# Sums into the residual in four steps over five units, weight sums one unit ahead of a pair, and the final norm's weights fetched at the last broad group's end

**Profiler page.** One profiled execution on the slowest core, in us unless ns is written; L12 is line 12 of the kernel. 1 busy time (PEld: TensorE's weight loads), 2 busy tenths in 40 slices (PEclk: granted clock), 3 DMA queues, 4 the chain that ended last, 5 costly groups with the idle time before them and its releaser, 6 DMA issues.

```text
span 1287.9 us, 14833 instructions
## 1 busy us (share of the span) xinstructions
PE 1256.0 (98%) x5576; PEld 1038.3 (81%) x5576; DVE 960.1 (75%) x1057; ACT 668.8 (52%) x808; POOL 138.1 (11%) x239
## 2 busy tenths in 40 slices
PE   9999999999999999989999999999999999999797
PEld 7888888888888888868877878787788877888676
DVE  6676567546776676668899787898878997787774
ACT  6654345444555344446565445564456644456443
POOL 0122001004211111100101000110001100010100
PEclk9999999999999999999999999999999999999899
DMA  9698856756977778776767655776567765665751
GB/s 331 244 304 266 259 181 217 224 189 204 285 240 212 239 275 264 245 227 238 249 219 258 213 182 191 255 254 213 180 208 256 229 231 186 210 211 216 266 193 66
DMA packets 83143, 293.91 MB, mean 228 GB/s; under 512 B 11320, under 2 KB 12416, under 8 KB 82432
## 3 DMA queue, kind: packets, MB, share of 16 engines
q1 hardware_dynamic: 67536, 243.04, 56.7%
q0 software_dynamic: 14528, 48.00, 12.3%
q10 hardware_dynamic: 1008, 1.92, 0.4%
HBM read 269.45 MB, written 23.47 MB: 227 GB/s over the span
## 4 chain that ended last, share of the span: by engine, by line
PE 74%; DVE 12%; DMA 7%; issue 3%; ACT 2%; POOL 1%; DVEq 0%; SPq 0%; ACTq 0%; POOLq 0%
PE bank L727 42%; PE bank L773 10%; PE bank L775 10%; PE bank L774 10%; DVE hl L1305 4%; DMA turned<-turn_rows 3%; DMA turn_rows<-blocks 3%; DMA raw<-weights 1%; ACT hl L1034 1%; DVE blocks L1545 1%; POOL turned L628 1%; DVE resid L1377 1%; DVE hid L1374 1%; DVE u_hl L1565 1%; PE bank L916 1%
## 5 line engine op out<-in xcount | busy, mean ns | idle before, releaser
L1305 DVE TENSOR_TENSOR hl<-raw,hl 128x1024 fp32r<-128x1024 f32 x327 | 397.3, 1232 | 194.0 <-ACT hl L1034 193.8
L1034 ACT ACTIVATE hl<-raw 128x1024 fp32r<-128x1024 f32 x327 | 341.5, 1056 | 357.9 <-PE bank L727 214.2
L727 PE MATMUL bank<-hl,x_hl 128*128 128x512 f32 (+1 forms) x1536 | 345.1, 385 | 0.0
L727 PEld LDWEIGHTS bank<-hl,x_hl 128*128 128x128 f32 x1536 | 284.0, 188 | 57.1 <-DVE hl L1296 0.8
L1305 DVE TENSOR_TENSOR hl<-raw_more,hl 128x1024 fp32r<-128x1024 f32 x124 | 148.3, 1218 | 39.3 <-ACT hl L1034 39.0
L773 PE MATMUL bank<-hl,hn_hl 128*128 128x512 f32 x432 | 169.1, 391 | 7.2 <-DVE resid L1615 4.8
L775 PE MATMUL bank<-hl,hn_hl 128*128 128x512 f32 x432 | 168.6, 390 | 0.0
L774 PE MATMUL bank<-hl,hn_hl 128*128 128x512 f32 x432 | 168.5, 390 | 0.0
L773 PE MATMUL bank<-hl,u_hl 128*128 128x512 f32 x378 | 149.0, 394 | 16.3 <-DVE hl L1305 10.2
L1034 ACT ACTIVATE hl<-raw_more 128x1024 fp32r<-128x1024 f32 x124 | 126.4, 1050 | 49.2 <-PE bank L775 43.0
L774 PE MATMUL bank<-hl,u_hl 128*128 128x512 f32 x378 | 147.9, 391 | 0.0
(11 more groups left out here) (227 smaller groups left out, 1314.7 us busy)
## 6 DMA issues: line engine op xcount, KB each, us to landing
raw<-weights SPq DMA_DIRECT2D x330, 512.0 KB, 4.5
raw_more<-weights SPq DMA_DIRECT2D x124, 512.0 KB, 4.7
turn_rows<-blocks POOLq DMA_DIRECT2D x34, 512.0 KB, 3.8
turned<-turn_rows POOLq DMA_DIRECT2D x96, 128.0 KB, 4.2
prob_rows<-prob_blocks POOLq DMA_DIRECT2D x8, 384.0 KB, 2.8
prob_t<-prob_rows POOLq DMA_DIRECT2D x32, 96.0 KB, 5.5
turned_h<-turn_rows POOLq DMA_DIRECT2D x20, 128.0 KB, 5.1
x_rows<-x_n POOLq DMA_DIRECT2D x2, 1024.0 KB, 8.6
```

The costliest lines, as they stand in the source:

```text
L727: return nc.tensor.matmul(bank[:, gr.pair + tb, 0:gr.cols], tile[:, k, x_part, tb * P:tb * P + P], w, start=k == 0 and not x_part and not ...
L1034: nc.scalar.activation(hl[:, slot, 0], raw_unit(u), ACT.Copy).then_inc(unit_hi, 1)
L1305: nc.vector.tensor_tensor(hl[:, slot, 1], raw_unit(u), hl[:, slot, 0].bitcast(F32), ALU.subtract).then_inc(unit_split, 1)
```

**Old kernel.**

- time, median of 3 runs: 1287.97 us (1287.66 to 1289.75)
- profiled execution: its time, its span: 1289.77 us, 1287.9 us
- TensorE matmul busy: 1256.0 us, 98%
- VectorE busy: 960.1 us, 75%
- ScalarE busy: 668.8 us, 52%
- one subtraction of a unit's split (VectorE, line 1305): 1.23 us, 327 + 124 times
- mean bandwidth: 228 GB/s
- first, mean and last clock of 40 slices, in tenths: 9, 9, 9 (8 in the one before the last)

**Task.**

```python
def reference(x, attn_norm, w_in, ..., w_out, mlp_norm, w_up, w_down, final_norm):
    ...
        h = h + (g_mla * y_mla + g_fox * y_fox) @ w_out[l]
        hn = rmsnorm(h, mlp_norm[l])
        u = jnp.square(jax.nn.relu(hn @ w_up[l]))      # 256 x 8192
        h = h + u @ w_down[l]                          # 256 x 2048
    return rmsnorm(h, final_norm)
```

**Modification.**

`into_resid` is cut into four steps, done after the splits of units 14, 15, 16 and 18 of the group (18 is the third unit of the next group); `sum_products` is cut into two, after 14 and 15. The weight sums of a pair, which were made in two pieces one and two units ahead of it, are made in one piece at the very end of the iteration of the unit before (in the first `up` group: at the start of the pair's own iteration), and their low parts at the start of the pair's iteration. The load of `gain_rows` is issued behind that of the last unit of the last broad group instead of behind that of its fifth. The multiplications by `gain_rows` move from the totals of the last broad group (after unit 17, counted from its start) to after units 20 and 21.

```diff
...
 DOUBLES = [gr for gr in GROUPS if gr.double]
+DOWN_DOUBLES = sum(gr.name[:4] == "down" for gr in DOUBLES)
...
         if gr.double:
             due[gr.u0 + 14].append(("p1 copied", gr))
-            due[gr.u0 + 14].append(("products summed", gr))
+            steps = (14, 15) if gr.name[:2] == "up" else (14, 15, 16, 18)
+            for step, later in enumerate(steps):
+                due[gr.u0 + later].append(("products summed", (gr, step)))
             due[gr.last + 2].append(("totals", gr))
         if gr.double and gr.name == LAST_DOWN:
             for c in range(2):
                 due[gr.last + 3 + c].append(("chunk squared", Chunk(gr.name, 2 * gr.g + c)))
+                due[gr.last + 5 + c].append(("chunk gained", Chunk(gr.name, 2 * gr.g + c)))
...
+        AHEAD_SUMS = {u for u in SEVEN_AT if u >= DEEP_FROM + DEEP_RING}
...
-                if u == BY[LAST_DOWN, 0].u0 + RING:
+                if u == BY[LAST_DOWN, 0].last:
                     sp.wait_ge(unit_used, BY[LAST_DOWN, 0].u0)
                     sp.dma_start(gain_rows[:], final_gain.partition_broadcast(P)).then_inc(gain_rows_in, 16)
...
             for u in range(N_UNITS):
                 if u in SEVEN_AT:
+                    if u not in AHEAD_SUMS:
+                        two_sums_to_hi(SEVEN_AT[u])
                     third_sum_to_hi(SEVEN_AT[u])
                 unit_to_hi(u)
-                if u + 1 in SEVEN_AT:
-                    two_sums_to_hi(SEVEN_AT[u + 1])
                 after(u)
...
                     elif what == "hidden":
                         hidden_squares(g)
+                if u + 1 in AHEAD_SUMS:
+                    two_sums_to_hi(SEVEN_AT[u + 1])
...
-            def two_sums(u):
...
                 n, b = SEVEN_AT[u], u + 1
                 dve.wait_ge(unit_loaded[RAW_SLOT[u]], RAW_NTH[u] * 16)
@@ -1314,22 +1327,19 @@
                     dve.wait_ge(seven_summed, n)
                 nc.vector.tensor_tensor(wsum[:, 0:2], raw_unit(u)[:, WIDE:].unsqueeze(1).broadcast_to([P, 2, WIDE]),
                                         raw_units(u, 2)[:, :, 0:WIDE], ALU.add).then_inc(wsum_pair, 1)
-
-            def other_sums(u):
...
-                n, b = SEVEN_AT[u], u + 1
                 dve.wait_ge(wsum_pair, n + 1)
                 then_wait(nc.vector.tensor_tensor(wsum[:, 2], wsum[:, 0], raw_unit(b)[:, 0:WIDE], ALU.add))
                 nc.vector.tensor_tensor(raw_unit(u)[:, WIDE:], wsum[:, 2], raw_unit(b)[:, WIDE:],
                                         ALU.add).then_inc(wsum_done, 1)
-                two_or_third_to_lo(n, 0, slice(0, 2))
-
-            def two_or_third_to_lo(n, third, c):
-
-                dve.wait_ge(wsum_rounded, 2 * n + third + 1)
+
+            def weight_sums_to_lo(u):
+
+                n = SEVEN_AT[u]
                 dve.wait_ge(wsum_done, n + 1)
-                nc.vector.tensor_tensor(wsum_lo[:, c], wsum[:, c], wsum_hi[:, c].bitcast(F32),
-                                        ALU.subtract).then_inc(wsum_split, 1)
+                for i, c in enumerate((slice(0, 2), slice(2, 3))):
+                    dve.wait_ge(wsum_rounded, 2 * n + i + 1)
+                    nc.vector.tensor_tensor(wsum_lo[:, c], wsum[:, c], wsum_hi[:, c].bitcast(F32),
+                                            ALU.subtract).then_inc(wsum_split, 1)
...
-            def sum_products(gr):
-
-                dve.wait_ge(p1_copied, gr.n + 1)
-                then_wait(nc.vector.tensor_tensor(hid[:, 0], bank[:, 6], hid[:, 1], ALU.subtract))
+            def sum_products(gr, step):
+
+                if step == 0:
+                    dve.wait_ge(p1_copied, gr.n + 1)
+                    then_wait(nc.vector.tensor_tensor(hid[:, 0], bank[:, 6], hid[:, 1], ALU.subtract))
+                    return
                 then_wait(nc.vector.tensor_tensor(hid[:, 2], hid[:, 0], bank[:, 7], ALU.add))
                 nc.vector.tensor_tensor(hid[:, 3:5], hid[:, 0:3:2],
                                         bank[:, 5].unsqueeze(1).broadcast_to([P, 2, WIDE]),
                                         ALU.add).then_inc(products_summed, 1)
-            def into_resid(gr):
+            def into_resid(gr, step):
                 left, right = chunk(2 * gr.g), chunk(2 * gr.g + 1)
-                dve.wait_ge(p1_copied, gr.n + 1)
-                dve.wait_ge(totals_done, gr.freed[0] - 1)
-                nc.vector.tensor_tensor(resid[:, 0, left], resid[:, 0, left], bank[:, 4], ALU.add)
-                then_wait(nc.vector.tensor_tensor(hid[:, 0], bank[:, 6], hid[:, 1], ALU.subtract))
-                then_wait(nc.vector.tensor_tensor(hid[:, 2], hid[:, 0], bank[:, 7], ALU.add))
-                nc.vector.tensor_tensor(resid[:, 1, left], resid[:, 1, left], hid[:, 2], ALU.subtract)
-                nc.vector.tensor_tensor(hid[:, 3:5], hid[:, 0:3:2], bank[:, 5].unsqueeze(1).broadcast_to([P, 2, WIDE]),
-                                        ALU.add).then_inc(products_summed, 1)
-                dve.wait_ge(products_summed, gr.n + 1)
-                then_wait(nc.vector.tensor_tensor(resid[:, :, right], resid[:, :, right], hid[:, 3:5], ALU.add))
+                if step == 0:
+                    dve.wait_ge(p1_copied, gr.n + 1)
+                    dve.wait_ge(totals_done, gr.freed[0] - 1)
+                    nc.vector.tensor_tensor(resid[:, 0, left], resid[:, 0, left], bank[:, 4], ALU.add)
+                    then_wait(nc.vector.tensor_tensor(hid[:, 0], bank[:, 6], hid[:, 1], ALU.subtract))
+                elif step == 1:
+                    then_wait(nc.vector.tensor_tensor(hid[:, 2], hid[:, 0], bank[:, 7], ALU.add))
+                    then_wait(nc.vector.tensor_tensor(resid[:, 1, left], resid[:, 1, left], hid[:, 2], ALU.subtract))
+                elif step == 2:
+                    nc.vector.tensor_tensor(hid[:, 3:5], hid[:, 0:3:2],
+                                            bank[:, 5].unsqueeze(1).broadcast_to([P, 2, WIDE]),
+                                            ALU.add).then_inc(products_summed, 1)
+                else:
+                    dve.wait_ge(products_summed, gr.n + 1)
+                    dve.wait_ge(totals_done, gr.freed[-1])
+                    nc.vector.tensor_tensor(resid[:, :, right], resid[:, :, right], hid[:, 3:5],
+                                            ALU.add).then_inc(resid_whole, 1)
             def totals_into_resid(gr):
...
                 dve.wait_ge(block_left, 3 * gr.n + 2)
+                if gr.m:
+                    dve.wait_ge(resid_whole, gr.m)
                 nc.vector.tensor_tensor(resid[:, :, left], resid[:, :, left], bank[:, 0:2], ALU.add).then_inc(totals_done, 1)
...
                 nc.vector.tensor_tensor(resid[:, 1, right], resid[:, 1, right], bank[:, 3], ALU.add).then_inc(totals_done, 1)
-                if gr.name == LAST_DOWN:
-                    dve.wait_ge(gain_rows_in, 16)
-                    for c, to in ((left, 1), (right, 3)):
-                        dve.wait_ge(totals_done, gr.freed[to])
-                        nc.vector.tensor_tensor(final[:, :, c], resid[:, :, c],
-                                                gain_rows[:, c].unsqueeze(1).broadcast_to([P, TB, WIDE]),
-                                                ALU.mult).then_inc(gained, 1)
+
+            def gain_chunk(g):
+
+                c = chunk(g)
+                dve.wait_ge(gain_rows_in, 16)
+                if g == 0:
+                    dve.wait_ge(totals_done, BY[LAST_DOWN, 0].freed[1])
+                else:
+                    dve.wait_ge(resid_whole, DOWN_DOUBLES)
+                nc.vector.tensor_tensor(final[:, :, c], resid[:, :, c],
+                                        gain_rows[:, c].unsqueeze(1).broadcast_to([P, TB, WIDE]),
+                                        ALU.mult).then_inc(gained, 1)
...
             for u in range(N_UNITS):
                 if u in SEVEN_AT:
-                    two_or_third_to_lo(SEVEN_AT[u], 1, slice(2, 3))
+                    if u not in AHEAD_SUMS:
+                        weight_sums(u)
+                    weight_sums_to_lo(u)
                 unit_to_lo(u)
                 after(u)
-                if u + 2 in SEVEN_AT:
-                    two_sums(u + 2)
-                if u + 1 in SEVEN_AT:
-                    other_sums(u + 1)
                 for what, g in DUE[u]:
...
                         reciprocal_rms(MLP_NORM)
                     elif what == "products summed":
-                        if g.name[:2] == "up":
-                            sum_products(g)
+                        gr, step = g
+                        if gr.name[:2] == "up":
+                            sum_products(gr, step)
                         else:
-                            into_resid(g)
+                            into_resid(gr, step)
+                    elif what == "chunk gained":
+                        gain_chunk(g.g)
...
+
+                if u + 1 in AHEAD_SUMS:
+                    weight_sums(u + 1)
...
```

(12 more changed lines are left out.)

**Effect.** Faster: a run takes 1.8% less time than it did.

The changed kernel takes 1265.61 us (median of 4 runs, 1264.23 to 1267.19) against 1288.28 us before (1287.66 to 1289.75): ratio 0.982, 95% interval 0.9807 to 0.9834, 22.7 us less. The profiled execution took 1264.23 us, with a span of 1262.3 us against 1287.9 us.

The account below looks back on a forecast made before the run. TensorE, 98% busy, was taken as the limit, so only its waits could be won: 12.6 + 6.1 + 2.0 = 20.7 us as the bound. Less 2 us for new waits, 1287.97 - 18.7 gave about 1269 us, range 1265 to 1277.

Parts of the forecast that it names:

- The short waits: Broad groups: TensorE's ten waits for a unit's split, from the list after unit 14; nearly all 12.6 us to go.
- The long wait: Last broad group: TensorE's 6.1 us wait for hidden values, begun by the final weights' fetch; issuing it later removes it.
- the transposition of the hidden values is queued behind it: Last broad group: VectorE stands until 1189.54 for the sixth unit, with the hidden values' transposition queued behind; 6.1 us wait.
- The clock: After the long stop, about 1212.6 to 1216.9: matmuls take 0.43 us instead of 0.23; ten times 0.2, 2 us won.
- new waits: VectorE's weight sums in a lump of about 2.6 us right before a pair; 2 us allowed against the gain.
- The feared 1.3 us at each of the 30 pairs: Other side: lump and low parts make each pair late, 39 us against 20.7 won, 1306 us; chance of slower 0.04.

**Why the prediction was right in size, and where its reasons were wrong.**

The forecast was 1269 us, in a range of 1265 to 1277 us; measured were 1265.61 us against 1288.28 us before, 0.6 us inside the range. The gain was 22.7 us where 18.7 us were forecast. The main cause is the one forecast: the sums of the products, which VectorE did in one piece (5.1 us where they go into the residual) ahead of the split of the next unit, no longer keep TensorE waiting. With this step alone the kernel took 1277.45 us against 1289.51 us, ratio 0.9907, about half of the whole gain (ratio 0.982).

- **The short waits, 12.6 us in ten, were to go nearly all.** Right: 0.2 us is left, and with the steps alone 1.9 us. Nine of them hung on the undivided sums. The tenth, 1.5 us in the last broad group, hung on VectorE's stand for a load held up by the fetch of the final weights, which the prediction saw and booked only under the long wait; it went with the weight sums moved alone, and with the fetch moved alone.
- **The long wait, 6.1 us in the last broad group, was to go with the fetch of the final weights.** It was for the first half of the hidden values. Right in size: for this half there is no wait left, and 0.7 us came for the other half. Right too in its beginning, the weight stream held up by SyncE's wait ahead of the fetch. Wrong in the step "the transposition of the hidden values is queued behind it" as the way to the wait. The transposition did start late, 7.1 us into the group. But with the weight sums moved alone it started 2.9 us into the group and TensorE still waited 6.0 us; and with only the fetch put back into the changed kernel it started 2.7 us into the group, as after the change, and TensorE waited 5.3 us. What is slow there are the transfers that bring the transposed values to DRAM and back: the weight loads stop for 15 us and then come together, and the store makes GpSimd wait 7.57 us instead of 3.12 us. With the stream held and the fetch left at the group's end, the store's wait was 7.82 us and TensorE's 6.6 us, in a kernel of 1271.26 us (there the fetch ran beside the load back). The order of VectorE's work is not without a part: with the fetch moved alone the store's wait was 3.29 us, the transposition 4.1 us into the group, and 2.5 us of TensorE's wait stayed.
- **The clock was to give 2 us.** Mis-sized as the cost that comes with stops: the same 5576 matmuls took 1256.0 us of busy time before and 1250.6 us after, 5.4 us. Counted in the trace as time above 0.23 us for each matmul, the ten behind the long wait cost 2.3 us, close to the forecast. Left out were the half clock behind the wait at the output projection's border (a first matmul of 0.77 us, five of 0.43 us and one of 0.32 us, 1.6 us too long in all) and the first matmul behind each short wait, which takes 0.50 us instead of 0.23 us, 2.7 us for ten. After the change all that is left of such costs is 1.6 us, so these three give 5.0 of the 5.4 us.
- **No term for the border of the output projection.** This is what the forecast lacked: a wait of 4.8 us became 1.4 us. VectorE made the first weight sums of the MLP ahead of the last sum into the residual and stood 2.26 us for their load; with the weight sums behind it, the sum into the residual came 3.7 us earlier. With the weight sums moved alone, this wait was 1.4 us as well and the kernel took 1281.28 us, ratio 0.9932. Wait and half clock together are worth about 4.8 us (3.4 us, and 1.6 us less the 0.2 us that the first matmul there still costs), more than the 4.0 us by which the forecast gain fell short. The prediction read the moved sums only as a risk, so without a term for them it lay near by the size of its other terms.
- **2 us were allowed for new waits.** 1.0 us came, for the low parts of the weight sums. The feared 1.3 us at each of the 30 pairs did not come: with the sums moved alone there were eight waits for a split, at most 2.1 us long, and with the steps beside them one of 0.2 us.

The sum by the traces: the waits that changed with the edits are 12.6 + 6.1 + 4.8 = 23.5 us before and 0.2 + 0.7 + 1.4 + 1.0 = 3.3 us after, 20.2 us; with 5.4 us of busy time that is the 25.6 us between the two spans. (A wait of 0.3 us in the output projection, ahead of the change, is left out. The two profiled executions are the longest of the one kernel and the shortest of the other; by medians it is 22.7 us.)

The sums in steps, the weight sums and the fetch, each moved alone, gave ratios of 0.9907, 0.9932 and 0.9953, whose product is 0.979 against 0.982 measured together; the intervals don't allow more to be made of the difference. The first two together, with the fetch left early, gave 0.9848.

The Trainium skill, "DMA: Bandwidth & Descriptors", section "Queues, rings and completion order", says that each DMA engine takes turns between the queues that have work for it, a packet at a time. The runs agree with what follows from it, that a transfer is drawn out by other queues' work (3.12 us of waiting for the store became 7.57 and 7.82 us), though no run here shows the order of the packets.

**What to carry to other kernels.**

When an engine works through a fixed list, what counts is how much stands between two items that the bottleneck needs. Cut a long item into pieces and put each behind the next urgent one, and never put work that waits for a load ahead of work that waits for nothing: here the same VectorE work in another order, with the fetch left where it was, took the kernel from 1289.51 us to 1269.84 us. A wait put into the queue that streams weights can cost even when no weight comes too late: here the loads that it held back came in one burst, and a store that ran beside them made its issuer wait 7.57 us instead of 3.12 us. Look for all lines of a waits view that the reordering touches, not only those that it was meant for.

**What the runs showed of the hardware.**

- The store of 512 KB of turned blocks made its issuer wait 3.12 us in the change's last broad group (3.29 us with the fetch alone moved), 6.79 us with a 1 MB fetch beside it, 7.57 us with seven held-back loads of 512 KB beside it and the fetch just landed, 7.82 us with the held-back loads and no fetch. It was not expected that the 1 MB alone would stretch it that far.
- A stop of TensorE costs more than its length. With the fetch put back, twelve matmuls behind the 5.3 us wait took 0.43 us instead of 0.23 us, and the granted clock was 0.50 from 1197.8 to 1201.8 us. In the chain of waits (start us, us, what):

```profile
1196.95 0.43 PE bank L782
...
1201.64 0.43 PE bank L781
1202.07 0.33 PE bank L782
```

- Half clock did not follow from the length of the last stop alone. With the fetch alone moved, one execution has both cases. Behind a stop of 2.52 us the first matmul took 0.50 us and the granted clock was 1.00 up to 1212 us (TensorE's timeline, in which neighbours overlap: at full speed a row lasts 0.39 to 0.40 us and starts 0.23 to 0.24 us after the one before):

```profile
1208.63 0.50 PE L773 MATMUL bank<-hl,u_hl 128*128 128x512 f32 x1 [2.52 <-DVE u_hl L1565]
1208.97 0.40 PE L774 MATMUL bank<-hl,u_hl 128*128 128x512 f32 x1
```

Behind a shorter stop of 2.16 us, 19 us later, eight matmuls took 0.39 to 0.43 us, and the granted clock was 0.50 from 1228.7 to 1231.7 us (TensorE's timeline, then the chain):

```profile
1227.46 0.50 PE L773 MATMUL bank<-hl,u_hl 128*128 128x512 f32 x1 [2.16 <-DVE hl L1305]
```

```profile
1228.71 0.43 PE bank L774
...
1231.69 0.39 PE bank L775
```

What decides between the two is not shown. Nor does a longer stop bring more slow matmuls: behind the 6.6 us wait, with only the stream held, there were five of 0.43 us and one of 0.40 us.
